# Gate and branch projections with tokens in the rows, a merged sum turned by TensorE, and another order of the output projection's parts

**Profile.** The page is one execution under the profiler, slowest core; times in us unless marked ns, Lnnn a source line. Parts: engine busy times, 40 slices in busy tenths (PEclk is TensorE's granted clock), DMA queues, the critical chain, the costliest instruction groups (busy, mean ns, idle before and its releaser), DMA issues. The chain is left out here.

```text
span 1023.0 us, 17644 instructions
## 1 busy us (share of the span) xinstructions
PE 985.5 (96%) x6784; PEld 872.3 (85%) x6784; DVE 764.5 (75%) x1185; ACT 549.9 (54%) x843; POOL 47.3 (5%) x104
## 2 busy tenths in 40 slices
PE   6999999999999999999999999999999999999996
PEld 6877889999897888888889778999988878888885
DVE  5988997878765866879765669887887567656665
ACT  7455426475755645544463663545656565444543
POOL 5004000000000004000000110000000000000000
PEclk9999999999999999999999999999999999999999
DMA  9797438466654666686657853565565546666652
GB/s 339 230 191 179 125 103 268 147 168 184 181 148 124 244 189 183 190 228 187 191 145 206 169 156 104 151 196 152 179 182 168 141 128 188 194 191 188 186 187 80
DMA packets 64164, 181.37 MB, mean 177 GB/s; under 512 B 19729, under 2 KB 21777, under 8 KB 63441
## 3 DMA queue, kind: packets, MB, share of 16 engines
q1 hardware_dynamic: 63648, 179.91, 60.3%
q10 hardware_dynamic: 432, 0.32, 0.1%
HBM read 176.67 MB, written 3.54 MB: 176 GB/s over the span
## 5 line engine op out<-in xcount | busy, mean ns | idle before, releaser
L1289 DVE TENSOR_TENSOR s_w_lo<-s_raw,s_w_hi 128x1024 fp32r<-128x1024 f32 x312 | 374.1, 1227 | 95.6 <-ACT s_w_hi L914 92.0
L914 ACT ACTIVATE s_w_hi<-s_raw 128x1024 fp32r<-128x1024 f32 x312 | 320.1, 1054 | 180.2 <-PE p_T L1877 78.2
L1875 PE MATMUL p_T<-s_hT,s_w_hi 128*128 128x256 f32 x576 | 166.4, 289 | 1.5 <-ACT s_w_hi L914 1.5
L1876 PE MATMUL p_T<-s_hT,s_w_hi 128*128 128x256 f32 x576 | 163.4, 284 | 0.0
L1877 PE MATMUL p_T<-s_hT,s_w_lo 128*128 128x256 f32 x576 | 163.2, 283 | 0.0
L1875 PE MATMUL p_A<-s_w_hi,s_bT_hi 128*128 128x512 f32 x320 | 125.1, 391 | 2.5 <-DVE s_bT_lo L1289 2.5
L1877 PE MATMUL p_A<-s_w_hi,s_bT_lo 128*128 128x512 f32 x320 | 124.8, 390 | 0.0
L1876 PE MATMUL p_A<-s_w_lo,s_bT_hi 128*128 128x512 f32 x320 | 124.6, 389 | 0.0
L1875 PEld LDWEIGHTS p_T<-s_hT,s_w_hi 128*128 128x128 f32 x576 | 110.8, 192 | 5.5 <-issue 2.7
L1876 PEld LDWEIGHTS p_T<-s_hT,s_w_hi 128*128 128x128 f32 x576 | 110.9, 193 | 0.1
L1877 PEld LDWEIGHTS p_T<-s_hT,s_w_lo 128*128 128x128 f32 x576 | 110.9, 192 | 0.0
(11 more groups left out here) (269 smaller groups left out, 1826.6 us busy)
## 6 DMA issues: line engine op xcount, KB each, us to landing
s_raw<-in_weights SPq DMA_DIRECT2D x312, 512.0 KB, 3.7
s_bt<-in_ssm_bt SPq DMA_DIRECT2D x2, 1024.0 KB, 7.4
s_gates<-f_turn SPq DMA_DIRECT2D x16, 128.0 KB, 7.6
s_x<-in_x SPq DMA_DIRECT2D x1, 1024.0 KB, 10.1
s_dv<-in_ssm_bc SPq DMA_DIRECT2D x2, 512.0 KB, 8.9
u_turn<-s_st_y SPq DMA_DIRECT2D x4, 256.0 KB, 4.9
s_uB<-u_turn SPq DMA_DIRECT2D x16, 64.0 KB, 5.1
s_bt<-in_mem SPq DMA_DIRECT2D x1, 1024.0 KB, 7.1
```

Of the source, the lines that this page charges most:

```text
L914: return nc.scalar.activation(o, i, f, **kw)
L1289: return V.tensor_tensor(o, i0, i1, op)
L1875: mm(o, lhi, rhi, start=first, stop=False, **kw)
L1876: mm(o, lhi, rlo, start=False, stop=False, **kw)
```

**Timings so far.**

| | us |
|---|---|
| median of 3 runs (lowest to highest) | 1025.94 (1024.55 to 1026.02) |
| the profiled execution's own time | 1024.67 |
| its span | 1023.0 |
| TensorE matmul busy | 985.5 (96%) |
| TensorE weight load busy (overlaps) | 872.3 (85%) |
| VectorE busy | 764.5 (75%) |
| ScalarE busy | 549.9 (54%) |
| DMA, mean | 177 GB/s |

**Reference program.**

```python
for l in range(DEPTH):                       # 2 layers; SEQ = 256, D_MODEL = 1024
    h = rmsnorm(x, norm_mix[l])
    u, sq, sk, sv, dq, dk, dv, gate_logits = jnp.split(h @ w_in[l], split_idx, axis=-1)
    y_ssm = ...                              # diagonal SSM on u, GELU, GLU
    y_sb = ...                               # stick-breaking attention on sq, sk, sv
    y_da = ...                               # differential attention on dq, dk, dv
    branches = jnp.stack([y_ssm, y_sb, y_da], axis=2)             # each 512 wide
    proj = jnp.einsum('bsnc,ncd->bsnd', branches, w_branch[l])    # 512 -> 1024 each
    gates = jax.nn.sigmoid(gate_logits.reshape(bsz, seq, N_BRANCH, D_MODEL))
    x = x + jnp.sum(gates * proj, axis=2) @ w_out[l]
    ...                                      # cross-attention, squared-ReLU MLP
return rmsnorm(x, norm_final)
```

**Change tried.** The gate and branch units become kind "N". Gate units are now pairs: the two halves of the contraction accumulate in T0 (tokens 0 to 127) and T1 (tokens 128 to 255), and VectorE empties both banks after the second unit, scaled by the tokens' RMS factor `RC` instead of the row `r_row`. The gated sum `macc` then has tokens in the rows, so a new stage, `turn_m`, transposes it on TensorE (8 transposes for each half of the channels, 16 a layer) into X0 and X1 (first half) and T0 and T1 (second half), behind units 31 and 34; ScalarE and VectorE make the hi and lo parts out of these banks instead of out of `macc`. The output projection's four units change from the order (columns 0, rows 0), (columns 0, rows 1), (columns 1, rows 0), (columns 1, rows 1) to (columns 0, rows 0), (columns 1, rows 0), (columns 0, rows 1), (columns 1, rows 1). The last of the four `ssm_in` stages goes to bank A3 instead of A1.

```diff
--- before.py
+++ after.py
@@ -88,13 +88,15 @@
     wide("dk", "w_in", "N", 2560)
     wide("dv", "w_in", "N", 3072)
     for n in (1, 2, 0):
-        wide(("gate", n), "w_in", "T", 3584 + D * n, 4)
+        wide(("gate", n), "w_in", "N", 3584 + D * n, 4)
     add(("glu", 1), "ssm_w_glu", "T", KB, 512, 0, 512)
     add(("glu", 0), "ssm_w_glu", "T", KB, 512, 0, 0)
     for cb in range(2):
         for n in (1, 2, 0):
-            add(("branch", cb, n), ("w_branch", n), "T", KB, 512, 0, 512 * cb)
-    wide("wout", "w_out", "N", 0, 4)
+            add(("branch", cb, n), ("w_branch", n), "N", KB, 512, 0, 512 * cb)
+    for half in range(2):
+        for cb in range(2):
+            add(("wout", 2 * cb + half), "w_out", "N", 4, 512, 4 * half, 512 * cb)
     wide("xk", "w_xkv", "T", 0)
     wide("xq", "w_xq", "T", 0)
     wide("xv", "w_xkv", "N", BW)
@@ -218,6 +220,8 @@
         after(32, "stats", "mem", 1)
     after(33, "mem_diag")
     after(34, "mem_row")
+    for cb in range(2):
+        after(31 + 3 * cb, "turn_m", cb)
     for j in range(4):
         after(34 + j // 2, "mem_split", j)
     after(AT_UNIT["wout", 1], "stats", "cross", 0)
@@ -258,9 +262,9 @@
 
     if key[0] == "u":
         return [["A0", "A2"][key[1]]]
-    if key[0] in ("sq", "sk", "xk", "xq") or isinstance(key[0], tuple):
+    if key[0] in ("sq", "sk", "xk", "xq"):
         return ["T0", "T1"][key[1] % 2:][:1]
-    if key[0] in ("sv", "dq", "dk", "dv", "xv"):
+    if key[0] in ("sv", "dq", "dk", "dv", "xv") or isinstance(key[0], tuple):
         return ["T0", "T1"]
     if key[0] == "glu":
         return ["T0", "T1"] if key[1] else ["A0", "A1"]
@@ -279,7 +283,7 @@
 
     if key[0] in ("sv", "dq", "dk", "dv", "xv"):
         return key[1] == 0
-    if key[0] == "wout":
+    if key[0] == "wout" or isinstance(key[0], tuple):
         return key[1] % 2 == 0
     if key[0] == "down":
         return key[1] == 0
@@ -307,8 +311,9 @@
         ["X0"] if s[0] == "mm_f" else
         [["A3", "T0"][s[1]]] if s[0] == "mm_k" else
         ["A1"] if s[0] == "row" else
-        [["A1", "A0", "A1", "A1"][s[1]]] if s[0] == "ssm_in" else
+        [["A1", "A0", "A1", "A3"][s[1]]] if s[0] == "ssm_in" else
         TURN_BANKS[2 * s[2]:2 * s[2] + 2] if s[0] == "turn_x" else
+        [["X0", "X1"], ["T0", "T1"]][s[1]] if s[0] == "turn_m" else
         ["A2", "A0"] if s == ("ssm_out", 0) else
         ["A3"] if s[0] == "da_p" and s[1] % 4 == 0 else
         [["X0", "A0", "A1", "A2"][s[1]]] if s[0] == "xa_s" else
@@ -469,6 +474,13 @@
 
         def merged(cb):
             return (bT_hi[:, 0:4, :], bT_lo[:, 0:4, :]) if cb == 0 else (hT_hi[:, 4:8, :], hT_lo[:, 4:8, :])
+
+        def gate_rows(n, cb, t):
+
+            if n == 0:
+                return gates0[cb].rearrange("p (t k) n -> p t (k n)", t=NT)[:, t, :]
+            k0 = 8 if n == 2 else 0
+            return gates[:, k0:k0 + 8, :].rearrange("p (t k) n -> p t (k n)", t=NT)[:, t, 512 * cb:512 * cb + 512]
 
         def macc(cb, j):
             return dv[:, j, :] if cb == 0 else st_y[:, 0, 512 * j:512 * j + 512]
@@ -531,7 +543,7 @@
         da_hi = signal("da_hi", NT)
         glu_hi, glu_ready = signal("glu_hi", 2), signal("glu_ready", 2)
         gate_ready = signal("gate_ready", 4)
-        mg_made, mg_hi, mg_ready = signal("mg_made", 4), signal("mg_hi", 4), signal("mg_ready", 4)
+        mg_made, mg_hi = signal("mg_made", 4), signal("mg_hi", 4)
         mem_hi, mem_lo = signal("mem_hi", KD // 2), signal("mem_lo", KD // 2)
 
         xmax_ready, xw_ready = signal("xmax_ready", XA_HEADS), signal("xw_ready", XA_HEADS)
@@ -1003,10 +1015,13 @@
                     act.wait_ge(*st.at(*full_at(l, "X0", ("mm_f", t))))
                     fn(fT[:, :], bank["X0"][:, 0:P]).then_inc(*st.sig(*freed(l, "X0", ("mm_f", t))))
 
+                def flat(o):
+                    return o.rearrange("p k n -> p (k n)")
+
                 def gated(n):
 
-                    for i, bk in ((2, "T0"), (3, "T1")):
-                        act.wait_ge(*st.at(*freed(l, bk, (("gate", n), i))))
+                    for bk in ("T0", "T1"):
+                        act.wait_ge(*st.at(*freed(l, bk, (("gate", n), 2))))
 
                 def evac(u):
 
@@ -1019,9 +1034,6 @@
                     def take(o, bk, use, f=ACT.Copy, done=(chunk_done, 2 * u + 2), **kw):
                         act.wait_ge(*st.at(*done))
                         fn(o, bank[bk][:, :], f, **kw).then_inc(*st.sig(*freed(l, bk, use)))
-
-                    def flat(o):
-                        return o.rearrange("p k n -> p (k n)")
 
                     if kind in ("sv", "xv", "dq", "dk", "dv"):
                         dst = {"sv": vN, "xv": vN, "dq": dN[0], "dk": dN[1], "dv": dv}[kind]
@@ -1054,10 +1066,6 @@
                             gated(0)
                             for g0 in gates0:
                                 fn(flat(g0), flat(g0), ACT.Sigmoid).then_inc(*st.sig(gate_ready))
-                        if n == 0:
-                            for j in range(2):
-                                act.wait_ge(*st.at(mg_made, 2 * cb + j + 1))
-                                fn(merged(cb)[0][:, 2 * j:2 * j + 2, :], by_tile(macc(cb, j))).then_inc(*st.sig(mg_hi))
                     elif kind == "xq":
                         take(flat(qk[:, 2 * key[1]:2 * key[1] + 2, :]), b[0], key)
                     elif kind == "up":
@@ -1095,6 +1103,10 @@
                             k0 = 4 * s[1] + 2 * j
                             fn(dT[:, k0:k0 + 2, :].rearrange("p k n -> p (k n)"), bank[b][:, :])\
                                 .then_inc(*st.sig(*freed(l, b, s)))
+                    elif kind == "turn_m":
+                        for j, b in enumerate(stage_banks(s)):
+                            act.wait_ge(*st.at(*full_at(l, b, s)))
+                            fn(merged(s[1])[0][:, 2 * j:2 * j + 2, :], by_tile(bank[b][:, :])).then_inc(*st.sig(mg_hi))
                     elif kind == "sb_u":
                         z = z_b[s[1] % 2]
                         act.wait_ge(*st.at(*freed(l, "X0", s)))
@@ -1583,12 +1595,16 @@
                     elif kind == "xk":
                         scaled(qk[:, 4 + 2 * key[1]:6 + 2 * key[1], :])
                     elif isinstance(kind, tuple):
-                        n, i = kind[1], key[1]
-                        k0 = 2 * i + (8 if n == 2 else 0)
-                        if n == 2 and i == 0:
+                        n, cb = kind[1], key[1] // 2
+                        if not closes(key):
+                            return
+                        if n == 2 and cb == 0:
                             for bk in ("X0", "X1"):
                                 dve.wait_ge(*st.at(*freed(l, bk, ("turn", 1))))
-                        scaled(gates0[i // 2][:, 2 * (i % 2):2 * (i % 2) + 2, :] if n == 0 else gates[:, k0:k0 + 2, :])
+                        for t in range(NT):
+                            dve.wait_ge(*st.at(*rows_done(u, t)))
+                            V.tensor_scalar(gate_rows(n, cb, t), bank[b[t]][:, :], RC[:, t:t + 1], None, ALU.mult)\
+                             .then_inc(*st.sig(*freed(l, b[t], (kind, 2 * cb))))
                     elif key == ("glu", 0):
                         dve.wait_ge(*st.at(chunk_done, 2 * u + 2))
                         for j, bk in enumerate(b):
@@ -1606,8 +1622,7 @@
                         dve.wait_ge(*st.at(chunk_done, 2 * u + 2))
                         dve.wait_ge(*st.at(gate_ready, {1: 1, 2: 2, 0: 3 + cb}[n]))
                         for j, bk in enumerate(b):
-                            k0 = 4 * cb + 2 * j + (8 if n == 2 else 0)
-                            g = flat(gates0[cb][:, 2 * j:2 * j + 2, :] if n == 0 else gates[:, k0:k0 + 2, :])
+                            g = gate_rows(n, cb, j)
                             if n == 1:
                                 tt(macc(cb, j), bank[bk][:, :], g).then_inc(*st.sig(*freed(l, bk, key)))
                                 continue
@@ -1618,13 +1633,6 @@
                                 ins = tt(macc(cb, j), macc(cb, j), tmp[:, j, :], ALU.add)
                                 ins.then_inc(*st.sig(mg_made)) if n == 0 else ins.then_inc(*st.mid())
                             dve.wait_ge(*st.mine())
-                        if n == 0:
-                            for j in range(2):
-                                dve.wait_ge(*st.at(mg_hi, 2 * cb + j + 1))
-                                hi, lo = merged(cb)
-                                tt(lo[:, 2 * j:2 * j + 2, :], by_tile(macc(cb, j)),
-                                          f32(hi[:, 2 * j:2 * j + 2, :]), ALU.subtract)\
-                                              .then_inc(*st.sig(mg_ready))
                     elif kind in ("wout", "xo", "down"):
                         residual(key, b)
                     elif kind == "up":
@@ -1657,6 +1665,12 @@
                             dve.wait_ge(*st.mine())
                     elif kind == "p_k":
```

(23 more changed lines are left out.)

**Effect.** Slower: a run takes 0.66% more time than it did.

The changed kernel took 1032.07 us (median, 1031.32 to 1032.86) beside 1025.56 us for the kernel before: 6.5 us slower, ratio 1.0066 with a 95% interval of 1.0054 to 1.0079. The profiled execution has a span of 1031.1 us beside 1023.0.

The account below looks back on a forecast made before the run. TensorE was taken to bound the kernel where the change acts, with VectorE also binding beside the SSM work. The terms -7.6 + 4.2 - 1 + 3 to 4 gave about -1 us: 1024.5 us, range 1017 to 1033.

Parts of the forecast that it names:

- the strongest way to a slower time: VectorE's lag stops TensorE at four of six pair ends per layer for 1.5 us: 12 us instead of 4, giving 1033 us.
- Fewer and longer matmuls save TensorE time: 36 weight units go from 48 matmuls of 256 columns to 24 of 512, 5.76 to 5.55 us each: 7.6 us less.
- 32 transposes cost 4.2 us: The change adds 32 transposes on TensorE; eight take 1.04 us, so 4.2 us more.
- The move of the fourth SSM block to bank A3 brings 1 us: Moving it from A1 removes the transposes' 2.0 us wait on s_tmp; 1 us counted, since VectorE is saturated there.
- VectorE's late evacuations cost about 4 us: Gate pairs fill T0 and T1: stalls of 1.5 to 2 us near 192.30, 0.5 to 1 behind SSM work, each layer.
- Nothing was counted for the clock: The prediction's sum contains no term for TensorE's granted clock.
- The new order of the output projection costs nothing: In the output projection, the new order gives the second merged half one more unit of time, at no cost.

**Why the prediction missed the direction.**

The forecast was 1024.5 us, a small gain within 0.2% of the kernel before. Measured were 1032.1 us, 6.5 us slower. The time lies inside the stated range of 1017 to 1033 us, close to the case named as the strongest way to a slower time: VectorE's lag stopping TensorE at four pair ends of each layer for 1.5 us, 1033 us. That case had the mechanism, but its number comes near by luck. The stops were seven and uneven (0.3 to 5.4 us), they added up to 15.0 us and not 12, the low clock added 5.3 us that it did not count, and larger gains elsewhere made up for both.

The main cause: the two units of a gate pair now fill T0 and T1 together, and VectorE empties both only when it reaches them in its fixed order, up to 6.3 us after the start of the pair's last matmul. The next pair needs the same two banks, so TensorE stood still for 15.0 us in seven waits (longest 5.4 us), and behind three of them it ran at the lower of its two clock levels for a while. Three runs show it. With the gate units alone put back, one bank each in turn (a kernel of the same amount of work whose gates lie in another layout than what they multiply), it took 1025.0 us instead of 1032.1. With nothing of the change but TensorE's wait for both banks, the kernel before became 11.0 us slower (1036.7 us), 1.5 us of it by a stretch of low clock at the start of layer 1 that stands behind none of these waits. With the change complete, but the banks emptied by ScalarE ahead of its side work, it took 1017.7 us, 7.9 us faster than the kernel before.

Point by point:

- **Fewer and longer matmuls save TensorE time.** Right, and rather more than forecast. It was put at 0.21 us a unit, 7.6 us in all. A gate unit went from 6.01 to 5.73 us, 0.28 us less; for the 24 gate units that is 6.7 us, and the branch units gained about as much each.
- **32 transposes cost 4.2 us.** Too high. This took the duration of eight in a row, 1.04 us, as their cost, but a duration overlaps the start of what follows. The starts of the units around them show 0.25 to 0.76 us for each group of eight, some 2.4 us in all (the shift between units 31 and 32, and 34 and 35, less what the unit itself gained); the branch units, transposes and the output projection together came out 1.8 us ahead of the kernel before, 0.8 us of it because one wait of the output projection in layer 1 went.
- **The move of the fourth SSM block to bank A3 brings 1 us.** Not seen. With this move and the new order of the output projection alone the kernel took 1025.5 us beside 1025.7 (interval of the difference -1.1 to +0.7 us), and its trace shows no gain at the place. The wait of 2.0 us for the bank became a wait of 2.8 us for the next product of the same, saturated VectorE.
- **VectorE's late evacuations cost about 4 us.** This is the step that failed. The mechanism was named, but its size was taken as 1.5 to 2 us near 192 us and 0.5 to 1 us behind the SSM work, in each layer. Measured: 3.3 us at that place in each layer, and behind the SSM work 5.4 us in layer 0 and 1.7 us in layer 1; 15.0 us in all. At 192 us the lag was put at 2 to 3 us, but the unit ended at 188.9 and its evacuation starts at 192.3, 3.4 us later. Behind the SSM work no length was worked out, though the kernel before has it; the last matmul of unit 17 and its evacuation, layer 0:

```profile
142.17 0.28 PE L1877 MATMUL p_T<-s_hT,s_w_lo 128*128 128x256 f32 x1
...
148.57 0.69 DVE L1570 SCALAR_TENSOR_TENSOR s_gates<-p_T,s_r_row 128x512 f32<-128x512 f32 x1
```

VectorE works through 5.5 us of one SSM block ahead of this evacuation, so it starts 6.4 us after that matmul. The lateness cost nothing there, since unit 18 used the other bank. Bound to the next unit, all of that shows.

- **Nothing was counted for the clock.** This is a second term that the sum had at nothing, though the kernel before already shows a granted clock of 0.85 from 146 to 156 us, behind its wait of 2.0 us, and its unit 18 took 7.12 us instead of 6.01. In the changed kernel three units, behind waits of 5.4, 3.3 and 1.7 us, ran 1.5 to 2.6 us longer than at full clock (8.04, 8.31 and 7.25 us instead of 5.73), 6.4 us together, 5.3 us more than the 1.1 us lost to it before. The matmuls behind the long wait start 0.43 us apart instead of 0.23, at a granted clock of 0.50, the lower of its two levels (1.2 instead of 2.4 GHz). The Trainium skill, page "TensorE: Matmul & The Clock Gate", section "HAM oscillation — how this bites in real kernels", says that a TensorE that idles too long between bursts starts the next one at the half rate; this trace agrees in part, with 0.50 granted behind a wait of 3.3 us in layer 0. The length of the wait does not settle it here: behind the one of 3.3 us in layer 1 the granted clock stayed at 1.00, and behind one of 1.7 us there it fell.
- **The new order of the output projection costs nothing.** Right: in the changed kernel no wait on the merged sum is seen, and the part alone, with the bank, changed nothing in all. In layer 1 it even took a wait of 0.8 us away.

The sum, from the two profiled executions: +15.0 waits on the gate banks, +5.3 low clock, -4.6 waits of before that are gone (2.0, 1.0 and 1.6 us), -6.7 shorter gate units, -1.8 for branches, transposes and output projection; together +7.2 us, beside a span longer by 8.1 us. The remaining 0.9 us is spread over stretches that the change does not touch.

The Trainium skill, page "Perfetto Trace Analysis", section "Matmuls" under "Optimizing Tensor Performance", asks for matmul groups that rotate through different PSUM banks, so that the evacuation of one overlaps the matmuls of the next, and says that larger matmuls are more efficient. The change gained the second (0.28 us a unit) and gave up the first for the gate units. With VectorE emptying the banks the first was worth more (15.0 us of waits); with ScalarE emptying them promptly it was not (4.4 us of waits, and 7.9 us faster than the kernel before).

**What to carry to other kernels.**

When a change makes a buffer be released later, or makes its next user come sooner, read how late its release already is in the kernel before, at every place and not only where someone waits: lateness that nobody waits for is free only as long as the spare buffer is there. A layout with tokens in the rows turns a scale along the columns into a scale for each row, which ScalarE can apply while it empties the bank: moving that instruction off the crowded engine, and to the front of ScalarE's order, turned a loss of 6.5 us into a gain of 7.9 us. And where an engine is saturated, taking away one of the waits for it can bring up the next one: here a wait of 2.0 us became one of 2.8 us.

**What the runs showed of the hardware.**

- TensorE's granted clock fell to the half level behind idle stretches of 5.4, 3.3 and 1.7 us in the changed kernel, and behind one of 2.0 us amid small matmuls in the kernel before (0.85 over the 10 us from 146 to 156 us), yet stayed at 1.00 behind another of 3.3 us. A wait can thus cost nearly twice its length: 3.3 us of idle time and then 2.6 us on the following unit.
- With float32 products made of three matmuls each, as in this kernel, the same number of columns takes less time in matmuls of 512 (0.228 us apart) than of 256 (0.120 us apart): 5.73 instead of 6.01 us a unit.
- Emptying a 128x512 bank with a scale for each row took VectorE 0.75 us and ScalarE 0.69 us; the scale by a broadcast row in the kernel before took VectorE 0.69 us.
